# Chunk states of an S5 scan: where they are stored, and which engine writes them into the blocks

### What is the reference?

```python
br, bi = coef * b                                  # complex
bu = jnp.einsum('gpc,blgc->blgp', b_bar, u)        # re and im
h[t] = abar * h[t-1] + bu[t]                       # 32 groups x 64 states, complex
y = einsum(c_re, h_re) - einsum(c_im, h_im) + d * u
y = gelu(y); y = y * sigmoid(y @ w_glu + b_glu)
x = x + gate * (concat(attention * silu(za), y * silu(zs)) @ w_out)
```

### Which lines change?

The even chunk states of the prompt move into a dense array `Hev`, the sample states into `Hsam` (in the scratch tile `pt`). Odd states are never stored: their last addition writes into the blocks on VectorE. ScalarE copies sample states and, after `even_ready`, even states into the blocks; these copies stand in its program behind the last `hi_part` and `modulation_rows` of that stretch. A step of the recurrence becomes two products and one reduction over three terms. TensorE waits for six increments in a layer in place of two.

```diff
+        Hev = HY[:, 0:NI * JP].rearrange("p (r i k) -> p r i k", r=2, i=NI)
+        terms = HY[:, NI * JP:NI * JP + 6 * NI * (JP // 4)].rearrange("p (x r i k) -> p x r i k", x=3, r=2, i=NI)
...
-                pe.wait_ge(H_ready, (l + 1) * 2)
+                pe.wait_ge(H_ready, (l + 1) * 6)
...
+                def states_to_blocks(src, cols):
+                    for h in range(2):
+                        rows = slice(h * NST, (h + 1) * NST)
+                        fn(Hblk[rows, :, :, h, cols], src[rows], ACT.Copy).then_inc(H_ready, 1)
...
                     hi_part(l, 12 + m)
                     if m == 3:
                         modulation_rows(l, 4)
+                act.wait_ge(hblk_zero, (l + 1) * 2)
+                act.wait_ge(*work.taken(l, "h0"))
+                states_to_blocks(Hsam, slice(JP, J))
+                act.wait_ge(even_ready, l + 1)
+                states_to_blocks(Hev, slice(0, JP, 2))
...
-                    step.add(tt(rec[:, 0], H, a32, ALU.mult))
-                    step.add(tt(rec[:, 1], Hst[:, ::-1, :, 4 * k], a32i, ALU.mult))
-                    step.wait()
-                    own(tt(rec[:, 0], rec[:, 0], four[:, :, :, k], ALU.add))
-                    own(tt(fin[:, :, 0, :] if last else Hst[:, :, :, 4 * k + 4], rec[:, 0], rec[:, 1], ALU.add))
+                    step.add(tt(terms[:, 0, :, :, k], Hev[:, :, :, 2 * k], a32, ALU.mult))
+                    own(tt(terms[:, 1, :, :, k], Hev[:, ::-1, :, 2 * k], a32i, ALU.mult))
+                    own(v.tensor_reduce(fin[:, :, 0, :] if last else Hev[:, :, :, 2 * k + 2],
+                                        terms[:, :, :, :, k].rearrange("p x r i -> p r i x"), AX.X, ALU.add))
...
-                step.add(tt(Hst[:, :, :, 2:JP:4], Hst[:, :, :, 0:JP:4], a16, ALU.mult))
-                own(tt(cross, Hst[:, ::-1, :, 0:JP:4], a16i, ALU.mult))
-                own(tt(Hst[:, :, :, 2:JP:4], Hst[:, :, :, 2:JP:4], wide[:, :, :, 0::2], ALU.add))
-                own(tt(Hst[:, :, :, 2:JP:4], Hst[:, :, :, 2:JP:4], cross, ALU.add))
-                step.add(tt(Hst[:, :, :, 1:JP:2], Hst[:, :, :, 0:JP:2], a8, ALU.mult))
-                own(tt(prod, Hst[:, ::-1, :, 0:JP:2], a8i, ALU.mult))
-                own(tt(Hst[:, :, :, 1:JP:2], Hst[:, :, :, 1:JP:2], even, ALU.add))
-                own(tt(Hst[:, :, :, 1:JP:2], Hst[:, :, :, 1:JP:2], prod, ALU.add))
+                fours, twos = Hev[:, :, :, 0::2], Hev[:, :, :, 1::2]
+                step.add(tt(twos, fours, a16, ALU.mult))
+                own(tt(cross, Hev[:, ::-1, :, 0::2], a16i, ALU.mult))
+                own(tt(twos, twos, wide[:, :, :, 0::2], ALU.add))
+                tt(twos, twos, cross, ALU.add).then_inc(even_ready, 1)
+                dve.wait_ge(even_ready, l + 1)
+                step.add(tt(wide, Hev, a8, ALU.mult))
+                own(tt(prod, Hev[:, ::-1, :, :], a8i, ALU.mult))
+                own(tt(wide, wide, even, ALU.add))
                 dve.wait_ge(hblk_zero, (l + 1) * 2)
                 for h in range(2):
                     rows = slice(h * NST, (h + 1) * NST)
-                    cp(Hblk[rows, :, :, h, :], Hst[rows]).then_inc(H_ready, 1)
+                    tt(Hblk[rows, :, :, h, 1:JP:2], wide[rows], prod[rows], ALU.add).then_inc(H_ready, 1)
...
-                pool.wait_ge(H_ready, l * 2)
+                pool.wait_ge(H_ready, l * 6)
+                pool.wait_ge(fin_ready, l)
```

More of the change, by code:

```diff
@@ L331, in build @@
         HY = sb("HY", [P, 2 * NI * J])
-        Hst = HY[:, :].rearrange("p (r i j) -> p r i j", r=2, i=NI)
+        Hev = HY[:, 0:NI * JP].rearrange("p (r i k) -> p r i k", r=2, i=NI)
+        terms = HY[:, NI * JP:NI * JP + 6 * NI * (JP // 4)].rearrange("p (x r i k) -> p x r i k", x=3, r=2, i=NI)
         Ysb = HY[:, 0:G * J].rearrange("p (g j) -> p g j", g=G)
@@ L396, in build @@
         sm = sb("sm", [P, 3, 5, 8])
-        rec = sb("rec", [P, 2, 2, NI])
+        Hsam = pt[:, :, :].rearrange("p n x -> p (n x)")[:, 768:1024].rearrange("p (r i b) -> p r i b", r=2, i=NI)
         def arow_of(l, x):
@@ L486, in build @@
         hblk_zero = sem("hblk_zero")
+        even_ready = sem("even_ready")
         staged = sem("staged")
@@ L1963, in _ @@
                         dve.wait_ge(*work.ready(l, "h0"))
-                        cp(Hst[:, :, :, JP:J], work.bank(l, "h0")[:, 0:2 * P].rearrange(
+                        cp(Hsam, work.bank(l, "h0")[:, 0:2 * P].rearrange(
                             "p (r b i) -> p r i b", r=2, b=NB)).then_inc(work.emptied(l, "h0"), 1)
@@ L1979, in _ @@
                     carriers(l, 3)
-                step.add(v.memset(Hst[:, :, :, 0:1], 0.0))
+                step.add(v.memset(Hev[:, :, :, 0:1], 0.0))
                 dve.wait_ge(*work.taken(l, "h0"))
@@ L2012, in _ @@
                 a16, a16i = wide_of(S_A16R, JP // 4, quarter)
-                four, cross = (scan[:, 1, q * 256:(q + 1) * 256].rearrange("p (r i k) -> p r i k", r=2, i=NI)
-                               for q in range(2))
+                four = terms[:, 2]
+                cross = scan[:, 1, 0:2 * NI * (JP // 4)].rearrange("p (r i k) -> p r i k", r=2, i=NI)
                 step.add(tt(four, wide[:, :, :, 0::2], a16, ALU.mult))
@@ L2018, in _ @@
                 own(tt(four, four, cross, ALU.add))
-                own(cp(Hst[:, :, :, 4], four[:, :, :, 0]))
+                own(cp(Hev[:, :, :, 2], four[:, :, :, 0]))
                 if l:
@@ L2023, in _ @@
                 for k in range(1, JP // 4):
-                    H = Hst[:, :, :, 4 * k]
                     last = k == JP // 4 - 1
-                    step.add(tt(rec[:, 0], H, a32, ALU.mult))
-                    step.add(tt(rec[:, 1], Hst[:, ::-1, :, 4 * k], a32i, ALU.mult))
-                    step.wait()
-                    own(tt(rec[:, 0], rec[:, 0], four[:, :, :, k], ALU.add))
-                    own(tt(fin[:, :, 0, :] if last else Hst[:, :, :, 4 * k + 4], rec[:, 0], rec[:, 1], ALU.add))
+                    step.add(tt(terms[:, 0, :, :, k], Hev[:, :, :, 2 * k], a32, ALU.mult))
+                    own(tt(terms[:, 1, :, :, k], Hev[:, ::-1, :, 2 * k], a32i, ALU.mult))
+                    own(v.tensor_reduce(fin[:, :, 0, :] if last else Hev[:, :, :, 2 * k + 2],
+                                        terms[:, :, :, :, k].rearrange("p x r i -> p r i x"), AX.X, ALU.add))
                     if k == 1:
@@ L2051, in _ @@
                     rows = slice(h * NST, (h + 1) * NST)
-                    cp(Hblk[rows, :, :, h, :], Hst[rows]).then_inc(H_ready, 1)
+                    tt(Hblk[rows, :, :, h, 1:JP:2], wide[rows], prod[rows], ALU.add).then_inc(H_ready, 1)
                 b8, b8i = wide_of(S_A8R, NB, [P, 2, NI, NB])
-                part = [x[:, :, :, 0:NB] for x in (wide, prod)]
-                step.add(tt(part[0], Hst[:, :, :, JP:J], b8, ALU.mult))
-                own(tt(part[1], Hst[:, ::-1, :, JP:J], b8i, ALU.mult))
+                part = [terms[:, x] for x in range(2)]
+                step.add(tt(part[0], Hsam, b8, ALU.mult))
+                own(tt(part[1], Hsam[:, ::-1], b8i, ALU.mult))
                 own(tt(part[0], part[0], Ssb[:, :, :, JP:J], ALU.add))
```

### What did one profiled run look like?

How to read it: one execution, slowest core, us unless ns; L and a number is a source line. 1 busy time by engine, 2 the same in 40 slices (tenths; PEclk the granted TensorE clock), 3 DMA queues, 4 the chain that set the end, 5 groups by cost and what they waited for, 6 DMA issues and landing times.

```text
span 391.6 us, 8250 instructions
## 1 busy us (share of the span) xinstructions
PE 354.0 (90%) x3122; PEld 308.6 (79%) x3122; DVE 314.6 (80%) x676; ACT 197.2 (50%) x423; POOL 64.6 (16%) x58
## 2 busy tenths in 40 slices
PE   1998699999999799989999769999998999899992
PEld 1455389789888588978969769999996997689992
DVE  1686789988999958998779676889699679987862
ACT  2366355346453119777325556327543186874432
POOL 3200000020000460000799500000000000003430
PEclk9999979999999899999999859999999999999998
DMA  8999919796849988963993171491998269632303
GB/s 252 369 311 367 207 45 327 209 197 129 270 123 235 230 246 215 325 155 106 302 289 63 46 218 48 109 152 60 280 176 222 33 168 348 160 94 70 92 2 134
DMA packets 125125, 72.27 MB, mean 185 GB/s; under 512 B 63385, under 2 KB 111605, under 8 KB 124990
## 3 DMA queue, kind: packets, MB, share of 16 engines
q1 hardware_dynamic: 111118, 65.05, 61.9%
q10 hardware_dynamic: 13968, 6.69, 7.4%
HBM read 64.74 MB, written 6.59 MB: 182 GB/s over the span
## 4 chain that ended last, share of the span: by engine, by line
PE 40%; DVE 32%; DMA 6%; ACT 5%; issue 5%; SPq 3%; ACTq 2%; DVEq 0%
PE bank L691 38%; DVE w_lo L1711 6%; DMA raw<-in_w_in 2%; DMA R<-in_w_ada 2%; ACTq L1476 2%; ACT w_hi L1281 1%; SPq L539 1%; ACT R L1461 1%; DVE R L2092 1%; PE bank L798 1%; DMA y_turn<-HY 1%; DVE sqsum L1659 1%; DVE R L2052 1%; SPq L549 1%; DVE scan L2111 1%
## 5 line engine op out<-in xcount | busy, mean ns | idle before, releaser
L691 PE MATMUL bank<-h_hi,w_hi 128*128 128x320 f32 x448 | 139.3, 324 | 11.2 <-DVE h_lo L1918 8.2
L691 PE MATMUL bank<-h_lo,w_hi 128*128 128x320 f32 x448 | 135.2, 314 | 0.0
L691 PEld LDWEIGHTS bank<-h_hi,w_hi 128*128 128x128 f32 x448 | 86.2, 192 | 19.1 <-issue 13.6
L691 PEld LDWEIGHTS bank<-h_lo,w_hi 128*128 128x128 f32 x448 | 86.5, 193 | 0.2
L691 PE MATMUL bank<-h_hi,w_lo 128*128 128x320 f32 x448 | 82.7, 314 | 0.4 <-DVE w_lo L1711 0.4
L691 PEld LDWEIGHTS bank<-h_hi,w_lo 128*128 128x128 f32 x448 | 71.6, 193 | 0.7 <-DVE w_lo L1711 0.7
L1711 DVE TENSOR_TENSOR w_lo<-raw,w_hi 128x1024 fp32r<-128x1024 f32 x50 | 63.1, 1263 | 7.8 <-ACT w_hi L1281 7.4
L1281 ACT ACTIVATE w_hi<-raw 128x1024 fp32r<-128x1024 f32 x50 | 52.6, 1053 | 31.0 <-PE bank L691 15.9
L2317 POOL TENSOR_TENSOR ga<-xT,fing 128x320 f32<-128x320 f32 x4 | 6.5, 1630 | 141.7 <-DVE xT L2198 141.7
L691 PE MATMUL bank<-R,cT 128*32 128x512 f32 x136 | 21.0, 608 | 2.2 <-DMA R<-in_w_ada 1.7
L1461 ACT ACTIVATE R<-R,sm 128x128 f32<-128x128 f32 (+2 forms) x40 | 17.6, 442 | 8.7 <-issue 4.5
(11 more groups left out here) (321 smaller groups left out, 628.7 us busy)
## 6 DMA issues: line engine op xcount, KB each, us to landing
R<-in_w_ada SPq DMA_DIRECT2D x34, 512.0 KB, 7.2
raw<-in_w_in SPq DMA_DIRECT2D x32, 256.0 KB, 5.8
raw<-in_w_in SPq DMA_DIRECT2D x14, 512.0 KB, 6.2
raw<-in_w_out SPq DMA_DIRECT2D x32, 128.0 KB, 3.6
raw<-in_w_out SPq DMA_DIRECT2D x16, 256.0 KB, 4.7
raw<-in_w_ada SPq DMA_DIRECT2D x4, 512.0 KB, 8.1
R<-in_w_in SPq DMA_DIRECT2D x4, 512.0 KB, 9.6
raw<-in_w_glu SPq DMA_DIRECT2D x4, 512.0 KB, 5.4
```

The lines of the kernel that those rows point to most:

```text
L691: return nc.tensor.matmul(out_, lhsT, rhs, start=start, stop=stop, skip_group_check=free)
```

### How fast was the old version?

| what | value |
|---|---|
| time, median of 3 | 393.66 us (393.4 to 394.16) |
| profiled execution: time, span | 393.43 us, 391.6 us |
| busy share: TensorE, VectorE, ScalarE | 90%, 80%, 50% |
| share of the chain that ended last: TensorE, VectorE | 40%, 32% |
| mean TensorE clock granted, share of full | 0.966 |
| carried products start, first and second layer | 132.34 us, 301.50 us |
| SyncE's 12 issues of `Toep` in the first layer | 116.24 to 129.75 us |
| its next issues, weights of zs1 and two more | from 129.80 us |

### Did it help?

The changed kernel took 402.10 us (median of 4 executions, 401.04 to 405.76), the one before 393.91 us beside it: a ratio of 1.02, with a 95% interval from 1.015 to 1.025. It is slower, as forecast, but by 8.2 us and not by 4.1.

What follows compares the result with a forecast made beforehand. The prediction took the chunk states to bound the kernel, with ScalarE's copies into the blocks now late. Sum: 393.66 + 4.5 (first layer) + 0.1 (second layer) - 0.5 (won back) = 397.8 us, range 395.8 to 399.6.

Steps and rivals of the forecast that it cites:

- TensorE starts 4.5 us later in the first layer: First layer: ScalarE's state copies follow the late zs1 rounding and row copy; carried products start about 136.8 us, not 132.34.
- The estimate for the copies: ScalarE's four state copies, two of each kind, overlapping a little: 1.3 to 1.5 us together, after the row copy.
- About 0.1 us later in the second layer: Second layer: ScalarE reaches the copies at about 300.2 us, ends them at 301.6 against 301.5 before; VectorE's gain unused.
- Half a microsecond won back where weights are waited for: After the carried products: something like 0.5 us of the 4.5 us delay may be regained at later waits for weights.
- its other side: ScalarE reaches its copies before VectorE's odd states; TensorE's 2.7 + 1.7 us waits could go: about 389.3 us; chance faster 0.10.

### Why was the prediction right in its way and wrong in its size?

The main cause of the slowdown: ScalarE's copies of the states into the blocks stand, in its program, behind a weight rounding that waits 7.2 us for its weights, and TensorE, which needs the copies, stood idle 8.4 us in the first layer (2.7 us before the change) and then worked at half its clock. With the copies put ahead of that rounding the same kernel took 389.85 us in place of 402.03, and the kernel before, with nothing but a wait for that place in ScalarE's queue added, went from 394.07 to 397.23 us. The prediction named this mechanism, and it held. It forecast 397.8 us, with 399.6 us as the upper end; 402.1 us were measured. The step that failed: the forecast moved the start of TensorE's carried products and priced their length at nothing, as if they ran as fast behind a longer wait. They took 1.4 to 1.5 us more in the first layer and, in one of two profiles, 2.9 us more in the second. The copies were priced too short as well. Term by term:

- "TensorE starts 4.5 us later in the first layer": it started 5.6 us later in the profile, of which 0.8 us was there at 106 us, ahead of everything that was changed, and not when the changed kernel was run again; so 4.8 to 4.9 us. The estimate for the copies was the mis-sized part. I priced the sample states as 64x128; they are 64x256 (two parts, 16 groups, 8 samples). A copy of 64x512 was priced at no more than 0.58 us and took 0.68. The four took 2.25 us, not 1.3 to 1.5.
- A term was missing: the clock. After the longer wait the first 32 carried products took 6.80 to 6.94 us in place of 5.44, 1.4 to 1.5 us more, at a granted clock of 0.50. The kernel before paid for this already, at 0.50 from 134 to 136 us: with a wait of 0.84 us the same products took 3.81 us. I knew that the wait would grow from 2.7 to over 7 us and counted only the wait.
- "About 0.1 us later in the second layer": the start lost 0.8 to 1.1 us (in the first profile 309.71 against 301.50 us, less the 7.1 us brought along), since the copies are 0.8 us longer than estimated. On top, in one of two profiles the products there took 6.68 us in place of 3.81, at a granted clock of 0.50. With the copies put ahead of the rounding in the second layer alone the kernel took 398.38 us, 3.7 us less than the change.
- "Half a microsecond won back where weights are waited for": in the first profile nothing was, the delay was 7.1 us at 154 us and 7.1 us at 252 us. In the second it fell from 6.0 to 5.7 us there and, behind the second layer, from 10.2 to 9.2 us.

For the first profiled execution: 0.8 (between executions) + 4.8 (start) + 1.5 (clock) + 1.1 (second layer's start) is 8.2 of the 8.6 us by which the spans differ. For the second: 4.9 (start) + 1.4 (clock) + 0.8 (second layer's start) + 2.9 (its clock) is 10.0, of which 9.4 us are left at the end.

The gain that the change has in it was judged rightly as unused. VectorE's last write ended 2.0 us earlier in the first layer, or 2.8 us less the 0.8 us between executions: 1.0 from seven shorter steps, 0.8 from four shorter sums and products, 1.0 from the copy that is gone. With the copies in time the kernel beats the one before by 1.0 to 1.1%. That is near the 389.3 us that the prediction named for its other side, but partly by luck, since the sum behind that figure left the clock out as well: the first layer's products took 3.81 us there in place of 5.44. The three-term reduction is worth 1.5 us of it by the medians of two kernels whose times overlap: a step's distance to the next fell from 0.88 to 0.73 us. Four sums and products of 128x256 elements fell from 614 to 636 ns each to 418 to 428 ns when every second element was touched in place of every fourth. The page "SBUF — State Buffer" of the Trainium skill (section "Door 1: The DMA port swizzle") says that each access which crosses to a new line of 16 bytes, or four f32 elements, pays a penalty, and that one can stride for free up to four fp32 elements. The rows agree with the penalty and not with that limit: the stride of four was the slow one. (The arrays' rows also got shorter, and no run varied the stride alone.) Where the change made a stride of two dense, it gained nothing: sums and products of 128x512 took 686 to 696 ns before and 686 to 693 ns after.

What stays open: the changed kernel with the weights of that rounding loaded ahead of the 12 `Toep` transfers removed the first layer's delay in its profile, but its median (397.47 us) is 3.8 us above that profile's 393.67. The kernel with the copies ahead of the rounding took 2.3 us more when that load order and an earlier place of the sample copies were added, of which a wait for the `Toep` transfers explains 0.7. And a run that kept TensorE busy through the wait did not get faster (402.55 us), since another queue and a fall of the clock in the second layer took its gain; it shows the length of the products, not the price at the end.

### What carries over to other kernels?

When work moves to another engine, look at what stands ahead of it in that engine's program and what that waits for; a free engine by busy share (50% here) can be the last one in time. Put the copy that others wait for ahead of the rounding that nobody waits for yet. And when a wait of TensorE grows, price the matmuls behind it too, from rows that follow a long and a short wait: the wait of 8.4 us cost its own length and 3.1 us more than a wait of 0.84 us did.

### What did the runs show of the hardware?

The clock's fall is not a fixed price of a wait. The same 32 products took 3.81 us after 2.88 us of idling in one execution of the changed kernel and 6.68 us after 2.57 us in another. After 0.84, 1.17 and 1.73 us they took 3.81 us; after 5.68 and 8.43 us, 6.51 and 6.94 us. Between, the wait didn't order them: 5.44 us after 2.73, 2.90 and 3.58 us, 6.95 us after 3.57 us. Nor did the fall always come while the engine stood idle: behind the wait of 2.90 us the granted clock was 1.00 from 136 to 138 us, when the products had begun, and 0.50 from 138 to 140 us.

A copy from SBUF to SBUF of 64x512 f32 elements took 0.42 us on VectorE and 0.68 us on ScalarE, and of 64x256 0.28 and 0.41 us. Moving the copies to ScalarE made them longer and still paid, once they stood ahead of the rounding: 389.85 us against 391.83 us with them on VectorE. There they run beside VectorE's sums.
